# Cached attention values: probabilities as stationary operand in half of the array, page tokens streamed

## The edit

A page's row gets four more columns that hold one. The probabilities (128 tokens by 64) are now stationary and a page's 128 latents and one column of ones are streamed; even pages write partitions 0 to 63 of the bank, odd pages 64 to 127. The new tokens are a page of 128 rows of which the rest is zero. ScalarE copies the bank into SBUF, and one step later two products with a constant (`fold`, i mod 64 = j) add the halves and turn the result back: latents on partitions, and the sum of the probabilities in all of them. VectorE's sum over the probabilities falls away, and its division comes one step later. In the loop's tail the prompt's output products for m = 1 and m = 2 are spread over two steps.

```diff
-PAGE_COLS = 2 * P
+PAGE_COLS = 2 * P + 4
...
-                for j in range(PAGES):
-                    i = (s * GROUPS + j // 4) % PGROUPS
-                    mm(b[:, 0:64], pgroup[i][:, j % 4, P:2 * P], prob[s % 2][:, j, :], start=(j == 0), stop=False)
-                mm(b[:, 0:64], c_tok[0:TS, 2, :], prob[s % 2][0:TS, PAGES, :], start=False, stop=True)
-                pe.wait_ge(*on["s_sum"].at(l, s + 1))
-                mm(b[:, 64:P], cc("ones"), sls, **F).then_inc(banks.full("pv", l, s), 1)
+                for j in range(STILES):
+                    i, r = (s * GROUPS + j // 4) % PGROUPS, 64 * (j % 2)
+                    tokens = pgroup[i][:, j % 4, P:2 * P + 1] if j < PAGES else c_new
+                    last = mm(b[r:r + 64, 0:P + 1], prob[s % 2][:, j, :], tokens, start=(j < 2), stop=(j >= PAGES - 1))
+                last.then_inc(banks.full("pv", l, s), 1)
+
+            def cache_fold(l, s):
+
+                pe.wait_ge(*banks.emptied("pv", l, s))
+                b = banks.open("mix", "po", l, s)
+                pe.wait_ge(*banks.before("po", l, s))
+                mm(b[:, 0:64], pacc[s % 2][:, 0:P], cc("fold"), **F)
+                mm(b[:, 64:P], pacc[s % 2][:, P:P + 1].broadcast_to([P, P]), cc("fold"), **F).then_inc(banks.full("po", l, s), 1)
...
-                    if t == NB * GROUPS + 5:
-                        for m in range(1, EARLY):
-                            mixed_out_prompt(l, m)
+                    if t in (NB * GROUPS + 5, NB * GROUPS + 6):
+                        mixed_out_prompt(l, t - NB * GROUPS - 4)
...
                     if t % 4 == 1 and 0 <= t // 4 - 2:
                         cache_values(l, t // 4 - 2)
+                    if t % 4 == 2 and 0 <= t // 4 - 2:
+                        cache_fold(l, t // 4 - 2)
...
-            def cache_sum(l, s):
-                dve.wait_ge(*on["s_exp"].at(l, s + 1))
-                dve.tensor_reduce(sls, prob[s % 2].rearrange("p t c -> p c t"), AX.X, ALU.add).then_inc(V.fire(on["s_sum"]), 1)
...
+            def cache_evict(l, s):
+                b = banks.of("pv", l, s)
+                act.wait_ge(*banks.filled("pv", l, s))
+                copy(pacc[s % 2][:, 0:P + 1], b[:, 0:P + 1]).then_inc(A.free("pv", l, s), 1)
...
                 if s >= 2:
-                    act.wait_ge(*banks.emptied("pv", l, s - 2))
+                    act.wait_ge(*banks.filled("pv", l, s - 2))
```

More of the change, by code:

```diff
@@ L65 @@
           ("causal", 384), ("cos", T), ("sin", T), ("hmask", 4), ("bmask", NB), ("pmask", 4),
-          ("invn", 1), ("eps", 1)]
+          ("invn", 1), ("eps", 1), ("fold", 64)]
 def columns(table):
@@ L229, in trunk @@
         ckvn = sb("ckvn", T)
-        c_tok = sb("c_tok", 3 * P)[:].rearrange("p (i c) -> p i c", i=3)
-        small = sb("small", 584)
+        c_tok_t = sb("c_tok", 3 * P + 4)
+        c_tok = c_tok_t[:, 0:3 * P].rearrange("p (i c) -> p i c", i=3)
+        c_new = c_tok_t[:, 2 * P:3 * P + 1]
+        small = sb("small", 520)
         nsm = [0]
@@ L236, in tiny @@
             nsm[0] += n
-            assert nsm[0] <= 584
+            assert nsm[0] <= 520
             return small[:, at:at + n]
@@ L306, in trunk @@
         gst = view(4352, 64)
-        qtm = kept_t[:, 2048:2048 + 4 * T].rearrange("p (h t) -> p h t", h=4)
-        kwz_t = kept_t[:, 3328:3968]
+        qtm = kept_t[:, 8 * PAGE_COLS:8 * PAGE_COLS + 4 * T].rearrange("p (h t) -> p h t", h=4)
+        kwz_t = kept_t[:, 8 * PAGE_COLS + 4 * T:8 * PAGE_COLS + 4 * T + 640]
         kwz = kwz_t.rearrange("p (c f) -> p c f", c=5)
@@ L322, in trunk @@
         fleeting = [view(M + 2176 + i * 4 * PAGE_COLS, 4 * PAGE_COLS) for i in range(PGROUPS - KEPT)]
+        pacc = [view(7778 + 132 * i, 132) for i in range(2)]
         pgroup = [v.rearrange("p (j c) -> p j c", j=4) for v in kept + fleeting]
@@ L355, in trunk @@
         ssn, rsn = tiny(8), tiny(8)
-        smx, smt, sdg, sls = tiny(64), tiny(1), tiny(64), tiny(64)
+        smx, smt, sdg = tiny(64), tiny(1), tiny(64)
         srl = tiny(64)
@@ L394, in trunk @@
                "o_sq": 1, "o_rs": 1, "mix_gla": 1, "score_pad": 1, "k_summed": PAGES * NB + 1,
-               "key_rs": GROUPS * NB + 1, "s_max": NB, "s_diag": NB, "s_exp": NB, "s_sum": NB,
+               "key_rs": GROUPS * NB + 1, "s_max": NB, "s_diag": NB, "s_exp": NB, "c_pad": 1,
                "new_ready": 1, "mk_rs": 1, "mk_ready": 1, "mq_sq": 2, "mq_rs": 2, "qm_ready": 2,
@@ L811, in cache_values @@
                 pe.wait_ge(*banks.before("pv", l, s))
-                for j in range(PAGES):
-                    i = (s * GROUPS + j // 4) % PGROUPS
-                    mm(b[:, 0:64], pgroup[i][:, j % 4, P:2 * P], prob[s % 2][:, j, :], start=(j == 0), stop=False)
-                mm(b[:, 0:64], c_tok[0:TS, 2, :], prob[s % 2][0:TS, PAGES, :], start=False, stop=True)
-                pe.wait_ge(*on["s_sum"].at(l, s + 1))
-                mm(b[:, 64:P], cc("ones"), sls, **F).then_inc(banks.full("pv", l, s), 1)
+                for j in range(STILES):
[9 more added lines that the diff above has]
+                mm(b[:, 64:P], pacc[s % 2][:, P:P + 1].broadcast_to([P, P]), cc("fold"), **F).then_inc(banks.full("po", l, s), 1)
             def cache(l):
-                for t in range(NB * GROUPS + 6):
+                pe.wait_ge(on["c_pad"].sem, 1)
+                for t in range(NB * GROUPS + 7):
                     if t < NB * GROUPS:
@@ L863, in mixed_out @@
             def mixed_out(l):
-                pe.wait_ge(*banks.emptied("pv", l, NB - 1))
+                pe.wait_ge(*banks.emptied("po", l, NB - 1))
                 b = banks.open("mix", "ov_new", l)
@@ L1404, in cache_shift @@
                 TTO(sc, sc, spread(b[:, 0:64], 1, STILES), ALU.subtract).then_inc(V.free("mb", l, s), 1)
-            def cache_sum(l, s):
-                dve.wait_ge(*on["s_exp"].at(l, s + 1))
-                dve.tensor_reduce(sls, prob[s % 2].rearrange("p t c -> p c t"), AX.X, ALU.add).then_inc(V.fire(on["s_sum"]), 1)
             def cache_out(l, s):
-                b = banks.of("pv", l, s)
-                dve.wait_ge(*banks.filled("pv", l, s))
+                dve.wait_ge(*V.last)
+                b = banks.of("po", l, s)
+                dve.wait_ge(*banks.filled("po", l, s))
                 dve.reciprocal(srl, b[:, 64:P]).then_inc(V.step(), 1)
@@ L1415, in cache_out @@
                 TTO(olat[:, :, TP + NQ * s:TP + NQ * s + NQ], b[:, 0:64].rearrange("p (h q) -> p h q", h=HEADS),
-                              srl.rearrange("p (h q) -> p h q", h=HEADS), ALU.mult).then_inc(V.free("pv", l, s), 1)
+                              srl.rearrange("p (h q) -> p h q", h=HEADS), ALU.mult).then_inc(V.free("po", l, s), 1)
             def cache(l):
-                for t in range(NB * GROUPS + 7):
+                for t in range(NB * GROUPS + 8):
                     s = t // GROUPS
@@ L1424, in cache @@
                         if j == 1:
-                            if t % 4 == 1 and 0 <= s - 2:
-                                cache_sum(l, s - 2)
                             if t % 4 == 2 and 0 <= s - 1 < NB:
                                 cache_diag(l, s - 1)
-                            if t % 4 == 2 and 0 <= s - 2:
-                                cache_out(l, s - 2)
                             if t % 4 == 3 and 0 <= s - 1 < NB:
                                 cache_shift(l, s - 1)
+                            if t % 4 == 3 and 0 <= s - 2:
+                                cache_out(l, s - 2)
                     if 1 <= t <= NB * GROUPS:
@@ L1607, in queries @@
                 act.wait_ge(*banks.filled("ctok", l))
+                act.wait_ge(on["c_pad"].sem, 1)
                 copy(c_tok[:, 0:2, :], b[:, 0:256].rearrange("p (i c) -> p i c", i=2)).then_inc(A.step(), 1)
@@ L1773, in cache_group @@
                           ACT.Square).then_inc(A.free("key", l, t, j), 1)
+                    if t % 4 == 2 and j == 1 and 0 <= t // 4 - 2:
+                        cache_evict(l, t // 4 - 2)
                     if t and j == 1:
@@ L1780, in cache_exp @@
                 if s >= 2:
-                    act.wait_ge(*banks.emptied("pv", l, s - 2))
+                    act.wait_ge(*banks.filled("pv", l, s - 2))
                 exp(prob[s % 2], score[s % 2], scale=QK ** -0.5).then_inc(A.fire(on["s_exp"]), 1)
             def cache(l):
-                for t in range(NB * GROUPS + 4):
+                for t in range(NB * GROUPS + 7):
                     if t <= NB * GROUPS:
                         cache_group(l, t)
+                    elif t % 4 == 2 and 0 <= t // 4 - 2:
+                        cache_evict(l, t // 4 - 2)
                     if t == NB * GROUPS + 1:
@@ L2005, in mlp @@
                 store(io["fc_out"][l], fco_t)
+            pool.memset(c_tok_t[:, 2 * P:3 * P], 0.0).then_inc(G.step(), 1)
+            pool.memset(c_tok_t[:, 3 * P:], 1.0).then_inc(G.fire(on["c_pad"]), 1)
             pool.wait_ge(par_in, 16)
@@ L2148, in constants @@
```

(4 more changed lines are left out.)

## What the kernel has to compute

```python
def page_step(carry, pages):
    m, l, acc = carry
    c = lat_cache[layer, pages]
    kr_p = kr_cache[layer, pages]
    s = mla_scores(q_nope, q_rope, mla_keys(c, w_uk, kn_g), kr_p)
    m_new = jnp.maximum(m, jnp.max(s, axis=-1))
    p = jnp.exp(s - m_new[..., None])
    corr = jnp.exp(m - m_new)
    l = l * corr + jnp.sum(p, axis=-1)
    acc = acc * corr[..., None] + jnp.einsum('bhqk,bkc->bhqc', p, c.astype(jnp.float32))
    return (m_new, l, acc), None
...
o = jnp.einsum('bhqc,chv->bqhv', acc / l[..., None], w_uv)
```

## Where the time went without the edit

| | |
|---|---|
| median of 3 runs | 1595.49 us (1595.32 to 1599.95) |
| profiled execution, span | 1593.4 us |
| TensorE matmul busy | 1530.4 us (96%) |
| TensorE weight load busy | 1073.1 us (67%) |
| VectorE busy | 737.1 us (46%) |
| ScalarE busy | 457.6 us (29%) |
| GpSimd busy | 258.1 us (16%) |
| chain that ended last, TensorE's share | 89% |

### Profiler output for the unedited kernel

The page is one execution under the profiler, slowest core; times in us unless marked ns, Lnnn a source line. Parts: engine busy times, 40 slices in busy tenths (PEclk is TensorE's granted clock), DMA queues, the critical chain, the costliest instruction groups (busy, mean ns, idle before and its releaser), DMA issues.

```text
span 1593.4 us, 20211 instructions
## 1 busy us (share of the span) xinstructions
PE 1530.4 (96%) x6544; PEld 1073.1 (67%) x6544; DVE 737.1 (46%) x1446; ACT 457.6 (29%) x997; POOL 258.1 (16%) x494
## 2 busy tenths in 40 slices
PE   7988889999999999999999878999999999999999
PEld 5656656666777777777766655666668677777776
DVE  1345648788414344330014456488883243443300
ACT  1246335545213111110013372355541131111100
POOL 2000244332022100001100003333320220000000
PEclk9999879999988999999999998799998989999999
DMA  6330424333034344333443213233320343343332
GB/s 243 122 94 0 182 79 124 104 94 100 1 122 148 119 124 128 119 104 113 153 132 109 80 62 147 81 115 101 106 72 31 115 150 119 122 129 120 114 110 93
DMA packets 83627, 174.47 MB, mean 109 GB/s; under 512 B 12642, under 2 KB 51075, under 8 KB 82627
## 3 DMA queue, kind: packets, MB, share of 16 engines
q1 hardware_dynamic: 73872, 163.55, 31.9%
q0 software_dynamic: 9504, 9.19, 2.0%
q10 hardware_dynamic: 146, 0.44, 0.1%
HBM read 166.84 MB, written 6.29 MB: 109 GB/s over the span
## 4 chain that ended last, share of the span: by engine, by line
PE 89%; DVE 6%; ACT 3%; issue 1%; DMA 0%; SPq 0%; DVEq 0%
PE bank L443 34%; PE bank L783 14%; PE bank L1008 12%; PE bank L884 4%; PE bank L814 4%; PE bank L787 3%; PE bank L790 2%; PE bank L861 1%; PE bank L983 1%; PE bank L756 1%; ACT area L1564 1%; ACT area L1556 1%; PE bank L993 1%; PE bank L672 1%; PE bank L994 1%
## 5 line engine op out<-in xcount | busy, mean ns | idle before, releaser
L443 PE MATMUL bank<-xg,slot 128*128 128x320 f32 x2048 | 559.2, 434 | 9.2 <-DMA slot<-in_weights 9.2
L443 PEld LDWEIGHTS bank<-xg,slot 128*128 128x128 f32 x2048 | 390.1, 191 | 173.7 <-DMA slot<-in_weights 9.2
L1772 ACT ACTIVATE sq<-bank 128x512 f32<-128x512 f32 x256 | 151.7, 592 | 171.4 <-PE bank L783 163.9
L1364 DVE TENSOR_REDUCE small<-sq 128x8 f32<-128x512 f32 x256 | 169.3, 682 | 62.3 <-ACT sq L1772 59.9
L1008 PE MATMUL bank<-area,slot 128*128 128x320 f32 x704 | 189.8, 432 | 0.0
L1008 PEld LDWEIGHTS bank<-area,slot 128*128 128x128 f32 x704 | 133.8, 190 | 55.7
L1914 POOL DMA_DIRECT2D krT<-in_cache_r x256 | 127.3, 497 | 233.9 <-issue 224.6
L1564 ACT ACTIVATE area<-area 128x336 f32<-128x336 f32 (+4 forms) x112 | 63.2, 566 | 333.4 <-DVE area L1513 300.8
L1456 DVE TENSOR_TENSOR x<-x,bank 128x320 f32<-128x320 f32 x48 | 23.4, 487 | 270.6 <-PE bank L1008 174.8
L783 PE MATMUL bank<-wuk_nat,area 128*128 128x512 f32 x320 | 145.3, 597 | 0.0
L1901 POOL TENSOR_SCALAR xg<-x,par 128x320 f32<-128x320 f32 x48 | 58.4, 1224 | 289.6 <-DVE x L1456 283.6
(11 more groups left out here) (322 smaller groups left out, 1782.9 us busy)
## 6 DMA issues: line engine op xcount, KB each, us to landing
slot<-in_weights SPq DMA_DIRECT2D x216, 512.0 KB, 3.6
area<-in_cache SPq DMA_DIRECT2D x160, 128.0 KB, 2.1
kept<-in_cache SPq DMA_DIRECT2D x96, 128.0 KB, 2.1
slot<-in_weights SPq DMA_DIRECT2D x18, 384.0 KB, 4.2
krT<-in_cache_r POOLq DMA_DIRECT2D x256, 16.0 KB, 2.1
xg<-in_ssd_t SPq DMA_DIRECT2D x2, 1024.0 KB, 4.8
area<-in_ssd_n SPq DMA_DIRECT2D x2, 1024.0 KB, 13.1
hs_out<-area POOLq DMA_DIRECT2D x2, 1024.0 KB, 4.1
```

The source lines that it names most:

```text
L443: last = mm(out[:, 0:T], w[:, k, :], xg[:, k, :], start=(k == 0), stop=(k == KD - 1))
L1364: dve.tensor_reduce(ssk[:, t % 2, 8 * j:8 * j + 8], ksq[k % 3], AX.X, ALU.add).then_inc(V.fire(on["k_summed"]), 1)
L1772: f(ksq[k % 3], b[:, :].rearrange("p (h d) -> p h d", h=HEADS), ACT.Square).then_inc(A.free("key", l, t, j), 1)
```

## Forecast, written ahead of the run

TensorE was taken to bound the page loop: 1.8 us saved on page products less 0.23 us for the fold, net 1.55 us times 16 samples, 25 us, less 2 us. Forecast 1572 us, range 1563 to 1583.

## Timing with the edit

New time over old: 0.9844, so faster.

The changed kernel took 1570.07 us (median of 4 executions, 1567.59 to 1576.32) against 1595.4 us (4 executions of the kernel before on the same chip): ratio 0.9844, 95% interval 0.9819 to 0.9869, 25.3 us less. Measured again beside the experiments, it took 1573.48 us against 1596.05 us: ratio 0.9862 (0.9843 to 0.9880), 22.6 us less.

A forecast was written before the change was run, and what follows sets the result against it.

The forecast's parts named there:

- The saving per sample: Page loop on TensorE: 1.8 us saved on page products, 0.23 us given back by the fold, net 1.55 us a sample.
- TensorE bounds the page loop, the others stand beside the path: Loop over cached pages: TensorE busy 15.00 of 15 us; VectorE's lost sum and ScalarE's added copy don't set the time.
- The old products are bound by loading their weights: Page products before: 32 instructions a sample, 0.115 us each, bound by loading 128 x 128 weights, streaming only 64 columns.
- The pace of the new products: Page products after: 0.065 us per instruction, since products in different parts of the array overlap; 0.110 us without overlap.
- The forecast sum: Page products after: 34 instructions at 0.065 us, 2.2 us a sample in place of 3.98 us.
- the old block with its product with ones: Value products before: 3.98 us for a sample's page products, plus 0.23 us for the two instructions the fold replaces.
- The 2 us taken off: Off the 25 us total saving: page rows 16 bytes longer, the fold's hand-overs, and VectorE's reciprocal and product in the tail.
- The way to slower: Page products: alternating halves adds load and stream, 0.167 us for each of 34, giving 1626 us; chance of slower 0.05.
- The range: Whole kernel: 1563 to 1583 us around 1572 us, with chance 0.90 for faster by over 0.3%.

## Afterwards

### Why the prediction was right

**The time.** Forecast 1572 us, measured 1570.07 us (ratio 0.9844, interval 0.9819 to 0.9869). The saving per sample was put at 1.55 us and came out as 1.53 us: TensorE's period for one cached sequence went from 24.00 to 22.47 us. Times 16 that is 24.5 us, where the medians differ by 25.3 us, and by 22.6 us when both kernels were measured again.

**The main cause** is that products into different halves of TensorE's array run at the same time when they alternate. Instructions of the value products (pages by probabilities, two instructions for each f32 product) started 0.110 us apart before and start 0.055 us apart on average after: each half goes at 0.110 us, and the other goes beside it. With all products put into one half, the rest of the change kept, they started 0.112 us apart, and the kernel took 1601.35 us, 1.0028 (1.0004 to 1.0052) of the time before. So the turn round by itself gained nothing. Before, each instruction was held up by loading 128 columns of weights for 64 streamed; turned round, it loads 64 and streams 129, which in one half takes as long. Only the second half beside it brings the time down.

**TensorE bounds the page loop, the others stand beside the path.** Right. VectorE's sum over the probabilities, 2.02 us for each of 16 sequences, is gone; computed again in the changed kernel it left the time where it was (ratio to before 0.9860, beside 0.9862 without it).

**The old products are bound by loading their weights.** Right. In a kernel with all products in one half and the first 64 latents left out, 64-wide weights and 65 columns streamed, starts were 0.060 us apart, where 128-wide weights with 64 columns had 0.110. The Trainium skill, "TensorE: Matmul & The Clock Gate", section "LDWEIGHTS (loading the stationary operand)", puts a load at its columns divided by 1.2, in ns, which gives an estimate of 107 ns for 128 columns and 53 ns for 64. The 0.110 us measured here agrees; the 0.060 us only bounds the load of 64 from above, since 65 columns streamed need about 0.055 us themselves at the pace of the kernel's 320-column products (0.273 us).

**The pace of the new products.** Taken as 0.065 us from other places of the kernel, where four instructions in one half are followed by four in the other, or strips of 32 are used; measured 0.055. The forecast sum took 2.2 us for 34 instructions; to the next product the block took 2.12 us. The smaller size was offset: the old block with its product with ones took 4.24 us, of which the forecast had 3.98 and 0.23 us; the fold took 0.50 us (0.46 forecast); and 0.09 us at the entry to the block were not foreseen. The terms missed by up to 0.1 us each and cancelled, which is luck.

**The 2 us taken off** for longer page rows, hand-overs and the tail were about right, and hidden by the clock. Up to the eight products on the last latents that end it, each page loop shrank by 203.5 - 192.1 = 11.4 us, 0.8 less than 8 x 1.53 = 12.2 us: 1.6 us for both. Which of the three costs them no run took apart. Those eight products took 3.00 us before, at a mean granted clock of 0.59, and 1.83 us after, at 1.00, so that the loops as wholes shrank by 12.5 us each. The prediction had no term for this, nor for the stretch between the loops, which grew by 2.3 us and about undoes it.

**The way to slower** was that alternating between halves makes load and stream add up (0.167 us for each instruction). It does the opposite. With the same products in two halves, but nine in the one first and then eight in the other, the kernel took 1593.15 us; alternating took 1570.07 and 1573.48 us. The Trainium skill, "TensorEngine Tiling (Array Packing)", section "Key Properties", says that different tiles can load weights and multiply in parallel. The runs agree: with 65 columns streamed, starts were 0.060 us apart in one half and 0.030 us in two, twice the pace.

**The range**, 1563 to 1583 us, held the time. Part of the spread is the clock: the stretch ahead of the first page loop took 235.8 us in one execution of the changed kernel and 231.1 us in another, with granted clocks of 0.50 and 0.65 in the same 11 us.

### What to carry to other kernels

Where TensorE bounds a stage and a product streams few columns past full-width weights, read the distance of starts, compare it with the load and with the stream, and ask what bounds it; turning the operands round only trades one for the other. The gain comes when the smaller operand fits half of the array and neighbouring instructions go to different halves: alternate them product by product, since long runs in one half overlap only where the halves change. Four instructions in one half and then four in the other still overlapped (0.057 us apart in the memory attention), 18 and then 16 did not. Count what brings the halves together again, 0.50 us of TensorE for 2.12 us saved here.

### What the runs showed of the hardware that I had not expected

- Side by side, both loads and streams overlap: 0.030 us between starts for 65 columns in two halves against 0.060 us in one. A load of 64 columns, estimated as half of the 0.110 us that one of 128 took, would alone need 0.055 us. I had expected it to hold the pace there.
- A long run in one half followed by one in the other overlaps by a few instructions only: 0.38 us shorter than all in one half (3.50 against 3.88 us), where full alternation saves 1.76 us. The Trainium skill, "TensorE: Matmul & The Clock Gate", section "The mechanism", says that matmuls start and end in the order of the program. This trace differs in the starts: two instructions of the second half started, at 302.10 and 302.26 us, ahead of the last two of the first half, at 302.32 and 302.43 us, though the program has them behind. Only a few pass: with starts 0.110 us apart within a half, three of the first half had still to start when the second half began. Why not more is open.
- The block of 64-wide products costs 0.09 us at its entry: from the transpose ahead of it to its first start it is 0.20 us, where it was 0.11. The same 0.20 us stands behind its last instruction (303.86 to 304.06 us). The old block had two such steps inside, where the new tokens' product with its 64 rows followed 128-row products (302.28 to 302.48 us) and was followed by one (302.64 to 302.84 us). The Trainium skill, "TensorEngine Tiling (Array Packing)", section "Key Properties", says that changing the tiling mode drains the engine; the steps may be that. The transpose itself is a 64-wide product by its form, so the width alone does not decide it, and no run took it apart.
